# Forgetting attention with two heads per step, split fp32r scores and P normalised ahead of its transposes

## What was changed

A step now handles two heads: four score banks instead of three, with head 0 in partitions 0 to 63 and head 1 in 64 to 127 of the operands. The scores are five fp32r products per head: q and k are each split into a high and a low part (high x high, high x low, low x high), and the selection rows go with the high and low part of `cum`, which is stored in both row halves. GpSimd multiplies P by the reciprocal row sums before the transposes. P V has V as the stationary operand and leaves its result feature-major, the two heads in the two partition halves of one bank; the transposes of the result fall away, and its product with the gate, the high part and the low part follow per pair of heads inside the loop. The gate is transposed ahead of the loop (8 more tiles), where the sigmoid is also taken. VectorE makes the low parts of q and k. `attention` itself serves the later attentions as before.

```diff
@@ -123,6 +123,7 @@
         H_LO, HID_LO, WK_R = as_f32r("H_LO", H, "H"), as_f32r("HID_LO", HID, "HID"), as_f32r("WK_R", WK, "WK")
+        SC_R = as_f32r("SC_R", SC, "SC")
         XHI = 30
         sems = {}
...
@@ -159,7 +160,7 @@
             base["post"] += kind in ("ffn", "mixa", "mixc")
             base["hidden"] += kind in ("ffn", "ffnc")
             base["mix"] += {"ffn": 0, "ffnc": 0, "mem": 4}.get(kind, DT)
-            base["unit"] += {"mixc": 16 * TT, "mixb": 12 * TT, "mem": 4 * TT}.get(kind, 0)
+            base["unit"] += {"mixc": 8 * TT, "mixb": 12 * TT, "mem": 4 * TT}.get(kind, 0)
         NP_, NT, NN = base["P"], base["N"], base["norm"]
...
@@ -830,11 +831,7 @@
             if U >= 3:
                 pe.wait_ge(S("at_exp"), U - 2)
             o = PS[:, U % 3, 0:n]
-            extra = spec.get("extra")
-            mm = pe.matmul(o, spec["q"](h, t), spec["k"](h, n), start=True, stop=extra is None)
-            if extra:
-                mm = pe.matmul(o, *extra(h, n), start=False, stop=True)
-            mm.then_inc(S("at_scores"), 1)
+            pe.matmul(o, spec["q"](h, t), spec["k"](h, n), start=True, stop=True).then_inc(S("at_scores"), 1)
         def turn(u):
             h, t = units[u]
...
@@ -890,10 +887,6 @@
                 h, t = units[u]
                 U, n = U0 + u, spec["keys"](t)
                 dve.wait_ge(S("at_scores"), U + 1)
-                if spec.get("causal") is not None:
-                    o = PS[:, U % 3, n - 128:n]
-                    nc.vector.tensor_tensor(o, o, spec["causal"], ALU.add).then_inc(S("at_masked"), 1)
-                    dve.wait_ge(S("at_masked"), u + 1)
                 nc.vector.reduce_max(stat(1, U), PS[:, U % 3, 0:n], AX.X, negate=True).then_inc(S("at_max"), 1)
             if 0 <= u - 3:
                 h, t = units[u - 3]
...
@@ -905,6 +898,124 @@
                 spec["put"](h, t, PS[:, 5 + U % 2, 0:spec["dv"]], stat(3, U)).then_inc(S("at_out"), 1)
     return dict(pe=pe, act=act, dve=dve, n=N)
+def pair_attention(env, spec):
+    S, PS, AS, nc, ident = env["S"], env["PS"], env["AS"], env["nc"], env["ident"]
+    pairs, keys = spec["pairs"], spec["keys"]
+    N = pairs * TT
+    def unit(u):
+        return u // TT, u % TT, keys(u % TT)
+    def stat(i, U, n=2, j=0):
+        o = 2 * (U % 4) + j
+        return AS[:, i, o:o + n]
+    def pe(pe, U0):
+        def scores(u):
+            g, t, n = unit(u)
+            U = U0 + u
+            if u >= 2:
+                pe.wait_ge(S("at_exp"), U - 1)
+            products = spec["products"](g, t, n)
+            for k, pair in enumerate(products):
+                for i, (q, k_) in enumerate(pair):
+                    mm = pe.matmul(PS[:, 2 * (u % 2) + i, 0:n], q, k_, start=(k == 0), stop=(k == len(products) - 1))
+            mm.then_inc(S("at_scores"), 1)
+        def turn(u):
+            g, t, n = unit(u)
+            U = U0 + u
+            pe.wait_ge(S("at_norm"), spec["norm0"] + u + 1)
+            if u >= 1:
+                pe.wait_ge(S("at_copied"), U)
+            for i in range(2):
+                for b in range(n // 128):
+                    mm = pe.transpose(PS[:, 4 + i, 128 * b:128 * b + 128], spec["P"](u % 3, i)[:, 128 * b:128 * b + 128], ident)
+            mm.then_inc(S("at_turned"), 1)
+        def pv(u):
+            g, t, n = unit(u)
+            U = U0 + u
+            pe.wait_ge(S("at_copied"), U + 1)
+            if t == 0 and g >= 2:
+                pe.wait_ge(S("at_out"), U0 + TT * (g - 1))
+            for b in range(n // 128):
+                for i in range(2):
+                    mm = pe.matmul(PS[64 * i:64 * i + 64, 6 + g % 2, 128 * t:128 * t + 128], spec["v"](g, i, b),
+                                   spec["PT"](u % 2, i)[:, 128 * b:128 * b + 128],
+                                   start=(t == 0 and b == 0), stop=(t == TT - 1 and b == n // 128 - 1))
+            mm.then_inc(S("at_pv"), 1)
+        for u in range(N + 3):
+            if u < N:
+                scores(u)
+            if 0 <= u - 2 < N:
+                turn(u - 2)
+            if 0 <= u - 3 < N:
+                pv(u - 3)
+    def act(act, U0, at):
+        for u in range(N + 6):
+            if 0 <= u - 2 < N:
+                g, t, n = unit(u - 2)
+                U = U0 + u - 2
+                act.wait_ge(S("at_turned"), U + 1)
+                if u - 2 >= 2:
+                    act.wait_ge(S("at_pv"), U - 1)
+                nc.scalar.activation(spec["PT2"]((u - 2) % 2)[:, :, 0:n], PS[:, 4:6, 0:n], ACT.Copy).then_inc(S("at_copied"), 1)
+            if u < N:
+                g, t, n = unit(u)
+                U = U0 + u
+                act.wait_ge(S("at_max"), U + 1)
+                if u >= 3:
+                    act.wait_ge(S("at_turned"), U - 2)
+                for i in range(2):
+                    e = nc.scalar.activation(spec["P"](u % 3, i)[:, 0:n], PS[:, 2 * (u % 2) + i, 0:n], ACT.Exp, bias=stat(1, U, 1, i),
+                                             accum_out=stat(2, U, 1, i))
+                e.then_inc(S("at_exp"), 1)
+            if u >= 6 and (u - 6) % TT == TT - 1:
+                g = (u - 6) // TT
+                act.wait_ge(S("at_out"), U0 + TT * (g + 1))
+                spec["out_hi"](g).then_inc(S("mix_hi"), 1)
+    def dve(dve, U0, at):
+        for u in range(N + 7):
+            if u < N:
+                g, t, n = unit(u)
+                U, banks = U0 + u, slice(2 * (u % 2), 2 * (u % 2) + 2)
+                dve.wait_ge(S("at_scores"), U + 1)
+                if spec.get("causal") is not None:
+                    o = PS[:, banks, n - 128:n]
+                    nc.vector.tensor_tensor(o, o, spec["causal"].unsqueeze(1).to_broadcast([128, 2, 128]), ALU.add).then_inc(S("at_masked"), 1)
+                    dve.wait_ge(S("at_masked"), u + 1)
+                nc.vector.reduce_max(stat(1, U), PS[:, banks, 0:n], AX.X, negate=True).then_inc(S("at_max"), 1)
+            if 0 <= u - 1 < N:
+                g, t, n = unit(u - 1)
+                U = U0 + u - 1
+                dve.wait_ge(S("at_exp"), U + 1)
+                nc.vector.reciprocal(stat(3, U), stat(2, U)).then_inc(S("at_recip"), 1)
+            if u >= 6 and (u - 6) % TT == TT - 1:
+                g = (u - 6) // TT
+                dve.wait_ge(S("at_pv"), U0 + TT * (g + 1))
+                spec["out"](g, PS[:, 6 + g % 2, :]).then_inc(S("at_out"), TT)
+            if u >= 7 and (u - 7) % TT == TT - 1:
+                g = (u - 7) // TT
+                dve.wait_ge(S("mix_hi"), at + g + 1)
+                spec["out_lo"](g).then_inc(S("mix_lo"), 1)
+    def pool(pool, U0):
+        for u in range(N):
+            g, t, n = unit(u)
+            pool.wait_ge(S("at_recip"), U0 + u + 1)
+            for i in range(2):
+                p = spec["P"](u % 3, i)[:, 0:n]
+                o = nc.gpsimd.tensor_scalar(p, p, stat(3, U0 + u, 1, i), None, ALU.mult)
+            o.then_inc(S("at_norm"), 1)
+    return dict(pe=pe, act=act, dve=dve, pool=pool, n=N)
 def turning(env, name, nf, src, rows=None, banks=(7, 3)):
...
@@ -1165,30 +1276,50 @@
     NF = 16
     tok = lambda r, a: flat(r, a, TT * D).rearrange("p (t c) -> p t c", t=TT)
     q_tok, k_tok, v_tok, gate = tok(HID, 0), tok(HID, 8), tok(WK, 0), tok(WK, 8)
-    qT, kT = WK[:, 16:24, :], WK[:, 24:32, :]
+    WK_R, HID_LO, SC_R, H_LO = env["WK_R"], env["HID_LO"], env["SC_R"], env["H_LO"]
+    q_hi, q_lo, k_hi, k_lo = WK_R[:, 16:24, :], HID_LO[:, 8:16, :], WK_R[:, 24:32, :], SC_R
+    cum_hi, cum_lo = WK_R[:, 36, :], WK_R[:, 37, :]
     sel = flat(HID, 16, NF * 128).rearrange("p (h c) -> p h c", h=NF)
+    sel_r = flat(HID_LO, 16, NF * 128).rearrange("p (h c) -> p h c", h=NF)
     logf, cum, tmp = HID[:, 20, :], HID[:, 21, :], env["RS"][:, 0, :]
-    HI0 = 16
+    HI0 = 8
+    NT3 = 3 * DT
     qg = ST[:, 2, 0:1]
-    O = q_tok
-    def put(h, t, psum, recip_sum):
-        return nc.vector.scalar_tensor_tensor(out=O[:, t, HD * h:HD * h + HD], in0=psum, scalar=recip_sum,
-                                              in1=gate[:, t, HD * h:HD * h + HD], op0=ALU.mult, op1=ALU.mult)
-    def rows(h):
-        return slice(HD * (h % 2), HD * (h % 2) + HD)
-    att = attention(env, dict(
-        units=[(h, t) for h in range(NF) for t in range(TT)], dv=HD, keys=lambda t: 128 * (t + 1),
-        q=lambda h, t: qT[rows(h), h // 2, 128 * t:128 * t + 128], k=lambda h, n: kT[rows(h), h // 2, 0:n],
-        extra=lambda h, n: (sel[:, h, :], cum[:, 0:n]), causal=con("causal"),
-        v=lambda h, b: v_tok[:, b, HD * h:HD * h + HD],
-        P=lambda i: WK[:, 32 + i, :], PT=lambda i: WK[:, 35 + i, :] if i < 2 else env["RS"][:, 1, :], put=put))
-    turn_qk, read_qk = turning(env, "fox_qk", 16, lambda f, t: (q_tok if f < 8 else k_tok)[:, t, 128 * (f % 8):128 * (f % 8) + 128])
-    turn_o, read_o = turning(env, "fox_o", DT, lambda f, t: O[:, t, 128 * f:128 * f + 128])
+    def products(g, t, n):
+        qs = slice(128 * t, 128 * t + 128)
```

(86 more changed lines are left out.)

## The program it belongs to

```python
def mixer_c(h, w_in, forget_bias, q_norm_g, k_norm_g, w_out):
    """Forgetting attention: logit[t,s] = q_t.k_s/sqrt(d) + sum_{s<j<=t} log f_j, s <= t."""
    b, t, _ = h.shape
    f32 = jnp.float32
    proj = h @ w_in
    q, k, v, gate, f_logit = split_cols(proj, [D_FOX, D_FOX, D_FOX, D_FOX, N_FOX_HEADS])
    q = rms_norm(q.reshape(b, t, N_FOX_HEADS, HEAD_DIM), q_norm_g) * (HEAD_DIM ** -0.5)
    k = rms_norm(k.reshape(b, t, N_FOX_HEADS, HEAD_DIM), k_norm_g)
    v = v.reshape(b, t, N_FOX_HEADS, HEAD_DIM)
    log_f = jax.nn.log_sigmoid((f_logit + forget_bias).astype(f32))
    cum = jnp.transpose(jnp.cumsum(log_f, axis=1), (0, 2, 1))
    outs = []
    for blk in range(t // Q_BLOCK):
        q0 = blk * Q_BLOCK
        k_end = q0 + Q_BLOCK
        s = jnp.einsum('bqhd,bkhd->bhqk', q[:, q0:k_end], k[:, :k_end],
                       preferred_element_type=f32)
        s = s + cum[:, :, q0:k_end, None] - cum[:, :, None, :k_end]
        q_pos = q0 + jnp.arange(Q_BLOCK)
        mask = q_pos[:, None] >= jnp.arange(k_end)[None, :]
        prob = jax.nn.softmax(jnp.where(mask, s, -jnp.inf), axis=-1)
        outs.append(jnp.einsum('bhqk,bkhd->bqhd', prob.astype(v.dtype), v[:, :k_end]))
    o = jnp.concatenate(outs, axis=1).reshape(b, t, D_FOX)
    o = o * jax.nn.sigmoid(gate)
    return o @ w_out
```

## The kernel as it stood

| | |
|---|---|
| time, median of 3 | 3968.83 us (3954.45 to 3997.82) |
| the profiled execution | 3992.75 us, its span 3991.0 us |
| busy: TensorE / VectorE / ScalarE / GpSimd | 94% / 48% / 38% / 0% |
| granted TensorE clock, mean | 0.956 |
| chain that ended last, by engine | PE 89%, DVE 5%, ACT 3% |
| chain, lines of the attention helper | L834 4%, L857 3%, L846 2%, L836 1% |

### Its profile

The page is one execution under the profiler, slowest core; times in us unless marked ns, Lnnn a source line. Parts: engine busy times, 40 slices in busy tenths (PEclk is TensorE's granted clock), DMA queues, the critical chain, the costliest instruction groups (busy, mean ns, idle before and its releaser), DMA issues.

```text
span 3991.0 us, 56056 instructions
## 1 busy us (share of the span) xinstructions
PE 3738.4 (94%) x21784; PEld 3072.4 (77%) x21784; DVE 1927.8 (48%) x2830; ACT 1504.7 (38%) x2293; POOL 13.5 (0%) x33
## 2 busy tenths in 40 slices
PE   8999986799999999989999998889999989899998
PEld 6887765588878888976678878668788876687887
DVE  3443479554334433233444434445676344456763
ACT  3323421333233323343433334454444335454432
POOL 0000000000000000000000000000000000000000
PEclk9999986899999999987999998999999989999999
DMA  3233210122322233210022232002233320022333
GB/s 115 97 93 97 69 55 4 37 79 98 93 83 95 95 94 96 90 63 1 22 79 99 93 95 82 1 17 90 85 100 93 98 83 1 27 82 92 96 95 94
DMA packets 84246, 297.16 MB, mean 74 GB/s; under 512 B 9520, under 2 KB 9520, under 8 KB 83696
## 3 DMA queue, kind: packets, MB, share of 16 engines
q1 hardware_dynamic: 82512, 288.24, 23.0%
q0 software_dynamic: 1568, 6.56, 0.5%
HBM read 292.66 MB, written 2.10 MB: 74 GB/s over the span
## 4 chain that ended last, share of the span: by engine, by line
PE 89%; DVE 5%; ACT 3%; issue 2%; DMA 1%; SPq 0%; DVEq 0%; ACTq 0%
PE PS L252 21%; PE PS L243 20%; PE PS L244 20%; PE PS L834 4%; PE PS L857 3%; PE PS L329 2%; PE PS L330 2%; PE PS L332 2%; PE PS L846 2%; PE PS L363 2%; PE PS L836 1%; PE PS L922 1%; PE PS L275 1%; PE PS L276 1%; ACT WHI L215 1%
## 5 line engine op out<-in xcount | busy, mean ns | idle before, releaser
L243 PE MATMUL PS<-WK_R,WHI 128*128 128x512 f32 (+1 forms) x3712 | 1442.9, 389 | 13.7 <-ACT WK_R L581 11.0
L244 PE MATMUL PS<-WK_R,WLO 128*128 128x512 f32 (+1 forms) x3712 | 1437.3, 388 | 0.0
L219 DVE TENSOR_TENSOR WLO<-RAW,WHI 128x1024 fp32r<-128x1024 f32 x563 | 689.3, 1225 | 1266.9 <-ACT WHI L215 1263.9
L215 ACT ACTIVATE WHI<-RAW 128x1024 fp32r<-128x1024 f32 x563 | 596.1, 1059 | 1039.9 <-PE PS L252 835.8
L243 PEld LDWEIGHTS PS<-WK_R,WHI 128*128 128x128 f32 x3712 | 698.4, 188 | 169.5 <-issue 19.7
L244 PEld LDWEIGHTS PS<-WK_R,WLO 128*128 128x128 f32 x3712 | 698.6, 188 | 141.3 <-issue 0.7
L252 PE MATMUL PS<-H_LO,WHI 128*128 128x512 f32 x2712 | 683.2, 392 | 4.4 <-DVE H_LO L436 4.0
L252 PEld LDWEIGHTS PS<-H_LO,WHI 128*128 128x128 f32 x2712 | 508.3, 188 | 119.7 <-DVE H_LO L436 16.2
L252 PE MATMUL PS<-HID_LO,WHI 128*128 128x512 f32 x1056 | 263.2, 389 | 0.0
L252 PEld LDWEIGHTS PS<-HID_LO,WHI 128*128 128x128 f32 x1056 | 197.9, 188 | 40.9
L329 PE MATMUL PS<-WHI,WK_R 128*128 128x256 f32 (+1 forms) x736 | 191.9, 293 | 4.9 <-DVE WLO L219 4.9
(11 more groups left out here) (325 smaller groups left out, 3574.6 us busy)
## 6 DMA issues: line engine op xcount, KB each, us to landing
RAW<-in_ffn_gu SPq DMA_DIRECT2D x176, 512.0 KB, 3.5
RAW<-in_f_up SPq DMA_DIRECT2D x88, 512.0 KB, 3.7
RAW<-in_ffn_dn SPq DMA_DIRECT2D x64, 512.0 KB, 3.5
RAW<-in_c_in SPq DMA_DIRECT2D x32, 512.0 KB, 3.5
RAW<-in_f_dn SPq DMA_DIRECT2D x32, 512.0 KB, 3.5
RAW<-in_ffn_dn SPq DMA_DIRECT2D x32, 384.0 KB, 3.1
RAW<-in_a_in SPq DMA_DIRECT2D x22, 512.0 KB, 3.4
RAW<-in_b_out SPq DMA_DIRECT2D x16, 512.0 KB, 3.5
```

What stands on the lines that cost most here:

```text
L215: nc.scalar.activation(WHI[:, slot, :], RAW[:, slot, :], ACT.Copy).then_inc(S("w_hi"), 1)
L219: nc.vector.tensor_tensor(WLO[:, slot, :], RAW[:, slot, :], WHI[:, slot, :].bitcast(F32), ALU.subtract).then_inc(S("w_lo"), 1)
L243: pe.matmul(o, WHI[:, slot, w], hi(k), start=(first and b_ == 0), stop=False)
L244: pe.matmul(o, WLO[:, slot, w], hi(k), start=False, stop=False)
```

## Expected

TensorE, always busy in the 168 us attention, would stop being the only limit, a loop across engines setting 105 us. Saving 63 us, less 5 us preparation, plus 2 us end: 60 us less, 3909 us, 8 in 10 between 3865 and 3960 us.

## On the chip

Run time went down by 0.71%.

The changed kernel takes 3938.27 us (median of 19 executions, 3924.4 to 3942.14) against 3962.77 us before (19 executions): a ratio of 0.9929, 95% interval 0.9913 to 0.9945. It is 0.7% faster: 24.5 us by the medians, 28 us by the ratio, less than half of the 60 us forecast.

What follows compares the result with a forecast made beforehand.

Steps and rivals of the forecast that it cites:

- the favoured case: Whole kernel: faster by over 1%, chance 0.68; within 1% had 0.25, slower by over 1% had 0.07.
- the overlap: Score products, two heads at 512 keys: 2.2 us in series, or 1.1 us if the row halves run side by side.
- What the prediction put first: Attention scores: two fp32 products per head, 1.12 us each at 512 keys, become five fp32r products of 0.22 us each.
- Failed step 1: Forgetting attention before the change: about 168 us with TensorE always busy, 59 us at clock 0.51 and 109 us at 1.00.
- Failed step 2: Loop of a widest step: GpSimd's normalising of 2 x 512 columns takes about 1.0 us, estimated from its memset.
- 105 us: Attention stretch after the change: 80 us in all at full clock, 105 us with part at the low clock.
- The clock: Attention stretch: part expected at the low clock, because the clock was 0.50 where TensorE was only two thirds busy.
- Preparation and end: Around the attention: longer preparation (gate transposes, low parts of q and k) costs about 5 us, shorter end returns 2 us.
- The other side: Attention: gaps hold the clock at half, halves don't overlap; 210 us in all, kernel about 4016 us; slower by over 1% 0.07.

## Looking back

### Why the prediction was right in direction and too large

The direction was right, the size was not: 60 us forecast, 25 to 28 us measured. The time lies inside the range of 3865 to 3960 us, but the favoured case, faster by over 1%, did not come.

**What made it faster: the two heads' score products run side by side in the row halves of TensorE.** With as many products of the same shape, but those of the odd heads taken from the even heads' row half, the kernel took 3989.77 us, 0.5% slower than before; as changed it took 3938.27 us, 0.7% faster than before. With fp32 products in the new two-heads form the same move cost 59 us (3996.24 against 3937.56 us). The prediction named the overlap as a possibility (1.1 us in place of 2.2 us for a widest step, the step with 512 keys) and left it open; the changed kernel's ten products took 1.4 us. What the prediction put first, the split into five fp32r products in place of two fp32 ones, did not bring the gain: with two fp32 products per head in the new form the kernel took 3937.56 us, no different, with an interval of some 11 us either way. The split is not shown to be worth nothing: in the traces the loop of the attention, from the first scores to the first output product, took 132.2 us with fp32 and 118.9 us with fp32r, and without the overlap fp32r was 7 us faster. So the direction came out right by an overlap that the prediction left open, which is in part luck.

Two more parts of the change were not tested by themselves: half as many steps, and P V in its new form, where two heads' eight products of a widest step took 1.02 us and one head's four took 0.94 us before. The prediction had put 2.2 us for the eight, in series.

**Failed step 1, the length of the stretch before.** The prediction subtracted from an attention stretch of 168 us, 59 us of it at a clock of 0.51, and set the remainder against the median. That profile was of an execution of 3992.75 us. In one of 3965.41 us the loop took 145.3 us with the clock at 1.00. The 168 us were 23 us too many for an execution near the median, the largest single error. The sign was there beforehand: the profiled execution was 24 us above the median that the saving was taken from.

**Failed step 2, GpSimd's price.** The normalising of two heads at 512 columns, put at about 1.0 us from the 0.96 us of a fill of 1024 columns, turned out as 2 x 1.565 us: a fill's price did not carry over to a pass that also reads and multiplies. The loop took 118.9 us, not 105 us. With the normalising left out the loop took 83.4 us (3900.01 us); with VectorE doing it, at 484 ns per head, 90.3 us (3908.62 us). So GpSimd's price in place of VectorE's kept back 26 to 30 us, about as much as the change gained.

On GpSimd the Trainium skill, "GPSIMD Engine Reference", section 4.1 (Engine selection), says that one-input operations there run at roughly line rate. This case's traces do not agree: with one input tensor and one factor per row, 1565 ns against VectorE's 484 ns for the same operation and shape, a factor of 3.2.

**The clock.** The prediction expected part of the loop at the low clock, and 20-us windows of the changed kernel's loop show 0.65 to 0.91 where TensorE was busy 73 to 89%. Its reason, a window where TensorE was busy two thirds of the time at a clock of 0.50, is not borne out as a rule by these traces: in the same profile a window with TensorE busy 58% had 0.78, and the kernel before had 59 us at 0.51 with TensorE always busy. Leaving GpSimd's normalising out took 35.5 us off the loop, more than GpSimd's own share of 26 us in the chain of waits: TensorE waited 18.6 us less, and the same instructions took it 16.8 us less, at a mean clock of 0.96 in place of 0.80.

**Preparation and end.** Longer preparation was put at 5 us and measured 7.7 us; the shorter end at 2 us and measured 6.9 us. The two errors, 3 and 5 us, work against each other.

The sum closes: 60 forecast, less 23 (stretch), less 14 (loop), less 3 (preparation), plus 5 (end) is 25 us, and in the two traces the stretch differs by 25.6 us.

**The other side.** The slower case, with halves that do not overlap and a clock at half, was priced at 4016 us. (That sum leaves out the 2 us given back at the end.) The halves did overlap. Forced not to, with fp32r products, the kernel took 3989.77 us, its loop 172.7 us in place of the 210 us priced, and two 20-us windows stood at a clock of 0.50 and 0.51. So the loss without overlap was real and smaller than priced; but TensorE was busy 98% of those two windows, so gaps did not bring their half clock, and what did is not settled.

### What to carry to other kernels

Compare the time of the profiled execution with the median before subtracting a stretch from it, and look at the clock of that very stretch in a second execution. When a stage stops being bound by one engine, price each remaining engine's pass by a row of the same kind of operation. Where there is none, as for GpSimd here, treat the price as unknown or give the pass to an engine with a measured one. Products with 64 contraction rows (the length summed over, here the 64 features of a head) are worth placing in different row halves: here that decided between 0.7% faster and 0.5% slower.

### What the runs showed of the hardware

- Two fp32 score products of 64 rows and 512 columns in different row halves took 0.96 us together, 1.82 us in the same half. The Trainium skill, "TensorE: Matmul & The Clock Gate", "Part 3: Packing small matmuls — row/col tiling", says that products in distinct row groups run concurrently; the traces agree, with these numbers.
- Issue order did not decide the overlap: with head 0's five fp32r products issued first, head 1's first one still started at 1888.43 us together with head 0's second and before its third (1888.65 us). The Trainium skill, "TensorE: Matmul & The Clock Gate", "Part 3: Packing small matmuls — row/col tiling" ("The mechanism"), says that matmuls start and end in strict program order; this trace does not agree for the starts where the row halves differ.
- P V of two heads, whose results lie in the two partition halves of one bank, took 1.02 us for eight products of 128 columns; one head's four products of 64 columns took 0.94 us in the kernel before. That the two heads run side by side here too is read from these times and was not tested by a run.
- The kernel before, unchanged, ran its loop of always busy TensorE at a clock of 1.00 in one execution and for 59 us at 0.51 in another. What decided between the two is not settled by these runs.
